# SyncE's wait ahead of the second layer's first z2 loads and its store of the rows: the end of the MoE's last unit, or TensorE's first transposes

## What was changed

One wait of SyncE changes. In the second layer, the loads that have no earlier user of their place among the layer's dense units waited for the last use of a MoE unit; they now wait for the first raise of h1_ps, which TensorE makes behind its first four transposes of that layer. The stores of the rows come behind these loads in SyncE's program, so they start later too.

```diff
                     elif rl_place(n) == NRL:
                         sp.wait_ge(S["unit_used"], U_Z1[1])
                     elif l:
-                        sp.wait_ge(S["used_m"], n_blocks * NU)
+                        sp.wait_ge(S["h1_ps"], 1)
                     load_dense(l, n)
                     if l and n == U_Z1[1] + 2:
                         for t in range(NT):
```

## The program it belongs to

```python
    for l in range(DEPTH):
        h = rmsnorm(x, norm_mix[l])
        z = h @ w_in[l]
        aq, ak, av, bq, bkv, bkr = jnp.split(z, splits, axis=-1)
        ...
        x = x + mix @ w_out[l]

        h = rmsnorm(x, norm_ffn[l])
        x = x + hierarchical_moe(h, w_group[l], b_group[l], w_er[l], b_er[l], w1[l], w3[l], w2[l])

    return rmsnorm(x, norm_final)
```

## Baseline

| what | value |
|---|---|
| time, median of 3 runs | 1932.17 us (1927.52 to 1934.03) |
| the profiled execution's own time | 1933.65 us |
| its span | 1931.8 us |
| TensorE matmul busy | 1886.8 us (98%) |
| VectorE busy | 1437.1 us (74%) |
| ScalarE busy | 1217.5 us (63%) |
| DRAM traffic, mean over the span | 271 GB/s |
| mean granted TensorE clock | 0.992 |

### Its profile

One profiled execution on the slowest core, in us unless ns is written; L12 is line 12 of the kernel. 1 busy time (PEld: TensorE's weight loads), 2 busy tenths in 40 slices (PEclk: granted clock), 3 DMA queues, 4 the chain that ended last, 5 costly groups with the idle time before them and its releaser, 6 DMA issues.

```text
span 1931.8 us, 27066 instructions
## 1 busy us (share of the span) xinstructions
PE 1886.8 (98%) x9252; PEld 1571.1 (81%) x9252; DVE 1437.1 (74%) x1838; ACT 1217.5 (63%) x1538; POOL 162.3 (8%) x169
## 2 busy tenths in 40 slices
PE   9999999999999999999899999999999999999997
PEld 7978878888888888888789788788888888888885
DVE  5455544589899899999834655454898999999897
ACT  5455544357777777777634655434677777777775
POOL 1000000220010011010000000002200110110000
PEclk9999999999999999999999999999999999999999
DMA  5221193499999999999612222925999999999992
GB/s 173 71 66 45 52 236 114 185 332 395 391 383 365 386 385 366 381 389 373 217 66 59 66 65 74 239 90 183 371 394 384 385 367 376 393 370 375 386 381 99
DMA packets 158791, 503.54 MB, mean 261 GB/s; under 512 B 22410, under 2 KB 38794, under 8 KB 158704
## 3 DMA queue, kind: packets, MB, share of 16 engines
q1 hardware_dynamic: 146192, 459.70, 64.2%
q0 software_dynamic: 12512, 42.69, 7.6%
HBM read 490.18 MB, written 32.79 MB: 271 GB/s over the span
## 4 chain that ended last, share of the span: by engine, by line
PE 87%; DVE 6%; issue 2%; ACT 2%; DMA 2%; DVEq 0%; POOL 0%; SPq 0%; ACTq 0%; POOLq 0%
PE ps L1639 25%; PE ps L1641 25%; PE ps L1640 24%; PE ps L1882 3%; DVE wl L1115 2%; PE ps L1818 2%; PE ps L1868 2%; DMA yb<-yrows 2%; PE ps L2012 1%; PE ps L1973 1%; PE ps L1927 1%; PE ps L1985 1%; PE ps L1686 1%; DVE gb L1398 1%; DVE wl L1120 1%
## 5 line engine op out<-in xcount | busy, mean ns | idle before, releaser
L1115 DVE TENSOR_TENSOR wl<-raw,wh 128x2048 fp32r<-128x2048 f32 (+1 forms) x402 | 908.5, 2280 | 154.1 <-ACT wh L717 151.8
L717 ACT ACTIVATE wh<-raw 128x2048 fp32r<-128x2048 f32 (+1 forms) x406 | 754.3, 1884 | 64.6 <-PE ps L1641 64.0
L1639 PE MATMUL ps<-wh,xgh 128*128 128x512 f32 x1024 | 412.5, 403 | 0.2
L1641 PE MATMUL ps<-wh,xgl 128*128 128x512 f32 x1024 | 400.2, 391 | 0.0
L1640 PE MATMUL ps<-wl,xgh 128*128 128x512 f32 x1024 | 399.2, 390 | 0.0
L1641 PEld LDWEIGHTS ps<-wh,xgl 128*128 128x128 f32 x1024 | 192.2, 188 | 41.8
L1639 PEld LDWEIGHTS ps<-wh,xgh 128*128 128x128 f32 x1024 | 192.3, 188 | 37.7 <-issue 2.4
L1640 PEld LDWEIGHTS ps<-wl,xgh 128*128 128x128 f32 x1024 | 192.9, 188 | 36.1
L1639 PE MATMUL ps<-wh,hth 128*128 128x512 f32 x512 | 200.2, 391 | 3.1 <-DVE htl L1170 3.1
L1641 PE MATMUL ps<-wh,htl 128*128 128x512 f32 x512 | 200.0, 391 | 0.0
L1640 PE MATMUL ps<-wl,hth 128*128 128x512 f32 x512 | 199.3, 389 | 0.0
(11 more groups left out here) (320 smaller groups left out, 2658.6 us busy)
## 6 DMA issues: line engine op xcount, KB each, us to landing
raw<-in_w SPq DMA_DIRECT2D x512, 512.0 KB, 6.2
raw<-in_w SPq DMA_DIRECT2D x128, 1024.0 KB
raw<-in_w_gate SPq DMA_DIRECT2D x16, 1024.0 KB
xslots<-zrow POOLq DMA_DIRECT2D x2, 6240.0 KB, 36.2
raw<-in_w_out SPq DMA_DIRECT2D x8, 1024.0 KB
xg<-xslots POOLq DMA_DIRECT2D x14, 520.0 KB, 7.2
raw<-in_w_in SPq DMA_DIRECT2D x8, 800.0 KB
raw<-in_w_oa SPq DMA_DIRECT2D x4, 1024.0 KB
```

The lines of the kernel that those rows point to most:

```text
L717: return nc.scalar.activation(dst, src, ACT.Copy)
L1115: return V.tensor_tensor(dst, src, hi.bitcast(F32), ALU.subtract)
L1639: MM(dst, lh, rh, start=first, stop=False)
L1641: return MM(dst, ll, rh, start=False, stop=last)
```

## A guess before measuring

The prediction took a chain from the last y_product through adds, squares and the first diag to TensorE's transposes as the bound; at most 2.32 us of issue come off, nothing is paid later, sum 2.2 us: 1930.0 us, range 1926.0 to 1934.5 us.

## Measured

Run time stayed within half a per cent, down by 0.2%.

The changed kernel takes 1927.82 us (median of 14 runs, 1921.48 to 1932.45), the kernel before 1932.03 us (14 runs, 1925.38 to 1934.03): a ratio of 0.998, 95% interval 0.9971 to 0.9989. By the ratio the change gains 3.9 us (2.1 to 5.6 us).

A forecast was written before the change was run, and what follows sets the result against it.

The forecast's parts named there:

- Code fetched behind the traffic: At TensorE's overflow loop: its extra 3.9 us idle was read as code fetched behind z2's loads and the row stores.
- The loop without traffic: TensorE's passage of the overflow loop with an empty queue: should take 2.3 to 4 us.
- the extra time read off it: TensorE's idle 6.2 us against ScalarE's 2.30 us around the same overflow loop: 3.9 us extra, put down to traffic.
- At most 2.32 us come off: Before the second layer's transposes: the diag, done at 965.75 us, then ends the wait, so only 2.32 us of issue can go.
- The sum, 2.2 us: Whole kernel: predicted total gain of 2.2 us, about 0.1%, less than the spread of the runs.
- Nothing is paid later: After the transposes: later loads cost nothing, as z2's units have some 25 us and stored rows are wanted still later.
- The rival: Moved burst meets TensorE's next code fetches as transposes and z1 begin, costing 3.9 us: about 1934 us; chance of slower 0.04.

## Afterwards

### Why the prediction of about 2 us less was right, and where its sum was off

**The main cause.** At the end of the first layer, between its last product (y_product) and the transposes of the second layer's rows, TensorE passes a loop with branches (the code for overflow blocks, which does nothing with these inputs) and needs a block of code of 16 KB for it. That block comes over the same DMA engines as the data. In the kernel before, the three weight loads of z2, the later of the second layer's two input products, were issued 5.5 us before the end of y_product and filled the queues; the packet began 1.6 us behind the end of y_product instead of 1.35 us before it, and TensorE stood idle for 6.22 us instead of 3.21 us. In all six kernels traced with the loop the transposes begin 4.4 to 4.7 us after this packet does. With the overflow code left out of TensorE's program the packet is gone, the idle time is 0.84 us in spite of the old traffic, and the kernel takes 1925.69 us; then the later loads bring nothing more that shows (1925.88 us).

The Trainium skill, in "Runtime: NRT & Kernel Launch", section "Instruction fetch mechanics", says that a taken branch to a page of code outside the window "forces a DMA fetch of the target page before execution can continue", and that pages are of 16 KiB. The trace agrees: a packet of 16 KB ahead of the transposes, and none in the stretch where the overflow code was left out. Which instruction asks for it no trace shows.

**Code fetched behind the traffic (predicted without a row that names a fetch): right.** The row was to be had: the DMA view of a narrow window lists the instruction queue by itself, and showed the packet at 963.45 us amid data packets at a DMA share of 100%.

**The loads or the stores?** The change delays z2's loads and the stores of the rows, and the prediction took them together. It is the loads: with the loads alone put back early the kernel took 1932.52 us, no gain (ratio 1.0009, 0.9999 to 1.0019); with the stores alone put back early it took 1929.11 us (ratio 0.9977, 0.9967 to 0.9987), since by then the block was already on its way. A useless copy between two places in DRAM in the loads' old place undid the gain as well (1932.25 us).

**The loop without traffic, predicted at 2.3 to 4 us: right.** It left TensorE idle for 3.21 us. The packet, from 958.19 us on and 1.22 us long, was through when this idle time began at 959.54 us; what fills the 3.21 us is not shown. The prediction had set ScalarE's 2.30 us for the same loop against TensorE's 6.2 us; that was too low a measure, so the extra time read off it, 3.9 us, was too high: it was 3.0 us.

**At most 2.32 us come off, because the diag ends the wait: wrong.** This step failed. ScalarE makes one diag, a matrix with the scales of a row tile, for each of the four row tiles. The chain of waits of the kernel before put the end of such a diag at 965.75 us ahead of the 2.32 us of issue, and the prediction took that diag for the bound. But that was the third, and in the program the first group of transposes waits for the first diag alone. The timeline of ScalarE has them one by one, first of the kernel before, then of the changed one:

```profile
962.28 0.39 ACT L781 ACTIVATE diag<-ident,rs 128x128 f32<-128x128 f32 x1
963.87 0.39 ACT L781 ACTIVATE diag<-ident,rs 128x128 f32<-128x128 f32 x1
965.35 0.39 ACT L781 ACTIVATE diag<-ident,rs 128x128 f32<-128x128 f32 x1
```

```profile
959.93 0.39 ACT L781 ACTIVATE diag<-ident,rs 128x128 f32<-128x128 f32 x1
961.53 0.39 ACT L781 ACTIVATE diag<-ident,rs 128x128 f32<-128x128 f32 x1
```

The first diag was ready at 962.67 us before, 5.4 us ahead of the transposes. After the change it was ready at 960.32 us, and TensorE still came 2.43 us later. So no diag bounds the gain; the loop does on both sides, and the idle time fell by the whole 3.01 us. The profile of the changed kernel names a diag as what ended the 3.2 us, and there too it was not.

**The sum, 2.2 us: small, and near by luck.** In the traces the stretch that the change touches, from the end of y_product to the last sixteen transposes, is 2.63 us shorter: 3.01 us of idle time less, 0.38 us more as a few more transposes ran at the lower clock. The sum came near because two faults offset each other: its bound of 2.32 us was 0.69 us too low, and it had no term for the clock. In five of the six traces with the loop TensorE's granted clock fell to its lower level of 1.2 GHz in the idle time, and the 48 first transposes took 7.37 to 8.53 us. In the sixth, with the stores alone put back early, the idle time was 3.36 us, the clock stayed full, and they took 5.60 us; the stretch was 12.24 us against 14.88 us.

The measured gain is 3.9 us, 2.1 to 5.6 us; the interval holds the 2.63 us. The granted clocks of the executions say where the rest may lie. Averaged over 41 further executions of the kernel before the clock was 0.9920 (0.991 to 0.996), over the 14 of the changed kernel 0.9930 (0.991 to 0.997). Executions of the kernel before differ by some 1.4 us for each 0.001 (on average 1933.2 us at 0.991, 1931.7 us at 0.992, 1927.8 us at 0.995). So by an estimate from these some 1.4 us of the gain go with the higher clock, and 2.5 us are left. Where in the run the clock stays up more often is not shown.

**Nothing is paid later: right, as far as the times resolve it.** Against the end of y_product z2's loads were issued 11 us later than before (5.3 us behind it in place of 5.5 us ahead). With the wait moved behind all transposes they were issued 12 us later still, ScalarE took up z2's first unit 26.3 us after the last sixteen transposes began, as in the kernels before and after the change, and the kernel took 1929.15 us (ratio 0.9976, 0.9964 to 0.9987), as good as with the change. The rival, that the moved burst would meet the next code fetches and cost 3.9 us there, did not come: the next instruction packet began at 961.5 us, ahead of the burst, which was issued from 964.82 us on, and TensorE was busy from its first transpose on.

### What to carry to other kernels

Here a loop that does no work made TensorE wait for a block of code that came through the DMA engines behind data. Where a trace shows the same, hold large prefetches that have slack back until the engine is through, or leave the loop out, which was worth more here (6.2 us against 3.9 us, by the ratios). An idle time put down to issue deserves a look at the instruction queue in a window of a quarter microsecond. A chain that names a producer as the last release should be held against the program: which of its instances does the first consumer really wait for?

### What the runs showed of the hardware that was not expected

- A fetch of 16 KB of code began some 1.35 us before the end of y_product when the queues were empty or only the stores were to come, and 1.15 to 2.0 us behind it when a burst (z2's loads, or a copy in their place) had been issued before. So a burst delayed it by 2.5 to 3.4 us. It was the start that was delayed and not the packet that got longer: the packet took 1.22 to 1.29 us on empty queues, and 0.96, 1.08 and 1.54 us among data.
- Whether TensorE's clock falls in an idle time was not told by its length alone at this size: idle times of 3.21 and 3.32 us were followed by some 6 us at a granted clock of 0.51 and 0.50 (1.2 GHz), one of 3.36 us by the full clock. Transposes that take 5.60 us at the full clock took 8.40 and 8.53 us then.
